# Own chunk's attention scores: seven two-part levels and a plain diagonal become three four-part levels and a joint diagonal, in 32-column quadrants

## The edit

Levels now cut a block into four parts: 128 tokens into parts of 32 (level 0), 32 into 8 (level 1), 8 into 2 (level 2). Level 3 does the pairs of tokens and the diagonal in one: keys unscaled, queries unscaled for the diagonal and scaled by one step of decay for the neighbour. The products of a level have 32 stationary columns (8 for sample tokens), and each writes into the quadrant of 32 PSUM partitions of its rows. The far blocks (level 0) are copied without a mask by ScalarE into `att`; levels 1 to 3 go by masks into `attq`, 32 wide, which ScalarE copies into the diagonal blocks of `att` at the end. The levels stand after items 9, 11 and 13 of M on TensorE, the last after `ya(1)`; on ScalarE `m_store(0)` and `m_store(2)` stand before the first exponential and before `rows_hi(8)`, and `m_store(4)` and `m_store(6)` before the exponentials of `dist` and `qb`.

```diff
-LEVELS = (64, 32, 16, 8, 4, 2, 1)
-SLEVELS = (4, 2, 1)
 QUAD = 32
-SMASKS = (0, HEADS * SLEN, HEADS * SLEN + HEADS * 4, HEADS * SLEN + 2 * HEADS * 4)
-N_MASK = len(LEVELS) * 64 + HEADS * SLEN + 3 * HEADS * 4
+NQ = CHUNK // QUAD
+LEVELS = (32, 8, 2, 1)
+LV = len(LEVELS)
+B8 = OWN // SLEN
+KEPT = (0, 3, 9, 13)
+RUNS8 = ((0, 24), (24, 16), (40, 8))
+RUNS2 = ((0, 6), (6, 4), (10, 2))
+N_MASK = 3 * 48 + 2 * HEADS * 12
...
-        dist = [at(f"dist{n}", [P, HEADS, OWN], F32, o_kT + 2176 * n) for n in range(2)]
-        qk = [at(f"qk{n}", [P, HEADS, OWN], F32, o_kT + 2176 * (2 + n)) for n in range(2)]
-        qb = at("qb", [P, HEADS, OWN], F32, o_kT + 2176 * 4)
-        att = at("att", [P, HEADS, CHUNK], F32, o_kT + 2176 * 5)
-        masks = at("lmask", [P, N_MASK], U16, o_kT + 2176 * 5 + 2048)
-        lmask = masks[:, 0:len(LEVELS) * 64].rearrange("p (l n) -> p l n", n=64)
-        assert 2176 * 5 + 2048 + 2 * N_MASK <= PT * 512 * 4
+        lev = [at(f"lev{n}", [P, HEADS * OWN + HEADS * B8 * 12], F32, o_kT + 5440 * n) for n in range(2)]
+        att = at("att", [P, HEADS, CHUNK], F32, o_kT + 5440 * 2)
+        attq = at("attq", [P, HEADS, QUAD], F32, o_kT + 5440 * 2 + 2048)
+        masks = at("lmask", [P, N_MASK], U16, o_kT + 5440 * 2 + 2560)
+        dist = at("dist", [P, HEADS, OWN], F32, o_kT)
+
+        def level_size(l):
+            return (96, CHUNK, OWN, 0)[l], (192, 192, B8 * 12, B8 * 12)[l]
+
+        def level_keys(l):
+            return lev[l % 2][:, 0:HEADS * level_size(l)[0]].rearrange("p (h n) -> p h n", h=HEADS)
+
+        def level_queries(l):
+            nk, nq = level_size(l)
+            return lev[l % 2][:, HEADS * nk:HEADS * (nk + nq)].rearrange("p (h n) -> p h n", h=HEADS)
+
+        qb = at("qb", [P, HEADS, OWN], F32, o_kT + 2176)
+        ktb = at("ktb", [P, HEADS, OWN], F32, o_kT + 5440)
+        assert 5440 * 2 + 2560 + 2 * N_MASK <= PT * 512 * 4
...
             def level(l):
-                pe.wait_ge(s["lev_qk"], l)
-                b = 2 + l % 2
+                pe.wait_ge(s["lev_qk"], l + 1)
+                b, src_k, src_q = 2 + l % 2, kown if l == 3 else level_keys(l), level_queries(l)
+                if l == 0:
+                    pe.wait_ge(s["r_tanh"], KT)
+                elif l == 1:
+                    pe.wait_ge(s["v_ok"], 4)
+                elif l == 2:
+                    pe.wait_ge(s["far_kept"], 1)
+                else:
+                    pe.wait_ge(s["lev_kept"], KEPT[1])
+                for h in range(HEADS):
+                    if l == 0:
+                        for i in range(NQ - 1):
+                            n = QUAD * (NQ - 1 - i)
+                            c0 = (0, 96, 160)[i]
+                            ins = pe.matmul(ps[QUAD * i:QUAD * (i + 1), b, h * P + P - n:(h + 1) * P], src_k[:, h, QUAD * i:QUAD * (i + 1)],
+                                            src_q[:, h, c0:c0 + n], start=True, stop=True)
+                    else:
+                        for g in range(NQ):
+                            ins = pe.matmul(ps[QUAD * g:QUAD * (g + 1), b, h * 48:(h + 1) * 48], src_k[:, h, QUAD * g:QUAD * (g + 1)],
+                                            src_q[:, h, 48 * g:48 * (g + 1)], start=True, stop=True)
                 if l >= 2:
-                    pe.wait_ge(s["lev_kept"], l - 1)
-                if l == 0:
-                    pe.wait_ge(s["bown_ok"], HEADS)
-                    pe.wait_ge(s["q_ok"], 2)
-                    pe.wait_ge(s["r_tanh"], KT)
-                    pe.wait_ge(s["v_ok"], 4)
                     for h in range(HEADS):
-                        pe.matmul(ps[:, 2, h * P:(h + 1) * P], kown[:, h, 0:CHUNK], qown[:, h, 0:CHUNK], start=True, stop=True)
-                    for h in range(HEADS):
-                        ins = pe.matmul(ps[QUAD * h:QUAD * h + SLEN, 3, 384:384 + SLEN], kown[:, h, CHUNK:OWN], qown[:, h, CHUNK:OWN],
+                        ins = pe.matmul(ps[QUAD * h:QUAD * h + SLEN, b, 192:204], src_k[:, h, CHUNK:OWN], src_q[:, h, 192:204],
                                         start=True, stop=True)
-                    ins.then_inc(s["lev_done"], 1)
-                    return
-                if l == 1:
-                    pe.wait_ge(s["lev_kept"], 1)
-                m = LEVELS[l - 1]
-                src = qk[l % 2]
-                for h in range(HEADS):
-                    late = src[:, h, 0:CHUNK].rearrange("p (n w m) -> p n w m", w=2, m=m)[:, :, 1, :]
-                    ins = pe.matmul(ps[:, b, h * 64:(h + 1) * 64], src[:, h, 0:CHUNK], late, start=True, stop=True)
-                if m in SLEVELS:
-                    for h in range(HEADS):
-                        late = src[:, h, CHUNK:OWN].rearrange("p (n w m) -> p n w m", w=2, m=m)[:, :, 1, :]
-                        ins = pe.matmul(ps[QUAD * h:QUAD * h + SLEN, b, 256:256 + SLEN // 2], src[:, h, CHUNK:OWN], late, start=True, stop=True)
                 ins.then_inc(s["lev_done"], 1)
 
...
             for j in range(PT, 2 * PT):
-                level(j - PT)
                 m_item(j)
+                if j >= PT + 2:
+                    if (j - PT) % 2 == 0:
+                        level((j - PT) // 2 - 1)
...
-            level(LV)
+            level(LV - 1)
+            pe.wait_ge(s["r_tanh"], KT)
             for h in range(3):
                 state(h)
             pe.wait_ge(s["kt_ok"], 1)
-            ktb = qk[0]
-            pe.wait_ge(s["lev_kept"], LV + 1)
+            pe.wait_ge(s["lev_kept"], KEPT[LV - 1])
             turn(lambda h: ktb[:, h, 0:CHUNK], CHUNK, HEADS, s["ktr_done"], 3)
             state(3)
...
+            pe.wait_ge(s["att_ok"], 1)
...
             def level_exp(l):
-                m = LEVELS[l]
-                n = CHUNK if m > SLEVELS[0] else OWN
                 act.wait_ge(s["lev_d"], l + 1)
-                v = dist[l % 2][:, :, 0:n].rearrange("p h (n w m) -> p h n w m", w=2, m=m)
-                act.activation(v[:, :, :, 0, :], v[:, :, :, 0, :], ACT.Exp, scale=-1.0 / GATE_NORM)
-                act.activation(v[:, :, :, 1, :], v[:, :, :, 1, :], ACT.Exp, scale=1.0 / GATE_NORM).then_inc(s["lev_e"], 1)
+                if l == 3:
+                    e = level_queries(3).rearrange("p h (n w) -> p h n w", w=12)[:, :, :, 8:12]
+                else:
+                    e = lev[l % 2][:, 0:HEADS * sum(level_size(l))]
+                act.activation(e, e, ACT.Exp, scale=1.0 / GATE_NORM).then_inc(s["lev_e"], 1)
+
+            def far_out():
+                act.wait_ge(s["lev_done"], 1)
+                act.wait_ge(s["att_zero"], 1)
+                for i in range(NQ - 1):
+                    rows = slice(QUAD * i, QUAD * (i + 1))
+                    src = ps[rows, 2, :].rearrange("p (h n) -> p h n", h=HEADS)[:, :, QUAD * (i + 1):CHUNK]
+                    ins = act.activation(att[rows, :, QUAD * (i + 1):CHUNK], src, ACT.Copy)
+                ins.then_inc(s["far_kept"], 1)
 
             values_turned(0)
             values_turned(1)
             rows_hi(7)
+            m_store(0)
+            m_store(2)
             level_exp(0)
             rows_hi(8)
-            m_store(0)
-            m_store(2)
             level_exp(1)
             rows_hi(9)
-            level_exp(2)
             rows_hi(10)
             values_turned(2)
+            far_out()
+            rows_hi(11)
+            level_exp(2)
+            rows_hi(12)
+            rows_hi(13)
             level_exp(3)
-            rows_hi(11)
-            level_exp(4)
-            rows_hi(12)
-            level_exp(5)
-            rows_hi(13)
+            m_store(4)
+            m_store(6)
             act.wait_ge(s["qb_d"], 1)
+            act.activation(dist[:, :, :], dist[:, :, :], ACT.Exp, scale=1.0 / GATE_NORM).then_inc(s["kt_e"], 1)
             act.activation(qb[:, :, :], bown[:, :, :], ACT.Exp, scale=1.0 / GATE_NORM).then_inc(s["qb_e"], 1)
             act.activation(dlast[:, :, 0:1], bown[:, :, CHUNK - 1:CHUNK], ACT.Exp, scale=1.0 / GATE_NORM)
             act.activation(dlast[:, :, 1:2], bown[:, :, OWN - 1:OWN], ACT.Exp, scale=1.0 / GATE_NORM).then_inc(s["dlast_ok"], 1)
-            level_exp(LV - 1)
-            m_store(4)
-            m_store(6)
-            act.wait_ge(s["kt_d"], 1)
-            act.activation(dist[0][:, :, :], dist[0][:, :, :], ACT.Exp, scale=1.0 / GATE_NORM).then_inc(s["kt_e"], 1)
+            act.wait_ge(s["lev_kept"], KEPT[LV - 1])
+            for g in range(NQ):
+                rows = slice(QUAD * g, QUAD * (g + 1))
+                ins = act.activation(att[rows, :, rows], attq[rows, :, :], ACT.Copy)
+            ins.then_inc(s["att_ok"], 1)
 
...
-            def halves(ap, m):
-                return ap.rearrange("p h (n w m) -> p h n w m", w=2, m=m)
+            def blocks(ap, n):
+                return ap.rearrange("p h (n w) -> p h n w", w=n)
+
+            def runs(l):
+
+                if l == 0:
```

(163 more changed lines are left out.)

## The program it belongs to

```python
b = jnp.cumsum(gc, axis=2)                          # log decays, g / GATE_NORM
diff = b[:, :, :, None, :] - b[:, :, None, :, :]
decay = jnp.exp(jnp.where(causal[:, :, None], diff, -jnp.inf))
att = jnp.einsum('bhtd,bhsd,bhtsd->bhts', qc, kc, decay)
o = (jnp.einsum('bhts,bhsv->bhtv', att, vc)
     + jnp.einsum('bhtd,bhdv->bhtv', qc * jnp.exp(b), S))
```

## The kernel as it stood

| What | Value |
|---|---|
| Time, median of 3 runs | 401.17 us (400.2 to 401.53) |
| Profiled execution, slowest core (core 2), span | 408.4 us |
| Spans of the 8 cores in it | 401.0 to 408.4 us |
| Mean granted TensorE clock, core 2 | 0.959 |
| PE, VectorE, ScalarE, GpSimd busy | 388.6, 242.6, 200.0, 86.3 us |
| Stretch 299.15 to 303.10 us: granted clock | 0.57 |
| Stretch 303.10 to 326.00 us: PE busy, granted clock | 22.90 of 22.90 us, 1.00 |
| Wait of PE for the store of M after its first half, cores 0, 4, 7, 2 | 0.5, 1.7, 1.2, 2.8 us |

### Profiler output for the unedited kernel

How to read it: one execution, slowest core, us unless ns; L and a number is a source line. 1 busy time by engine, 2 the same in 40 slices (tenths; PEclk the granted TensorE clock), 3 DMA queues, 4 the chain that set the end, 5 groups by cost and what they waited for, 6 DMA issues and landing times.

```text
span 408.4 us, 6360 instructions; the slowest of 8 cores (401.0 to 408.4 us)
## 1 busy us (share of the span) xinstructions
PE 388.6 (95%) x2601; PEld 369.8 (91%) x2601; DVE 242.6 (59%) x392; ACT 200.0 (49%) x270; POOL 86.3 (21%) x52
## 2 busy tenths in 40 slices
PE   1899999999999999999999999999979999999994
PEld 1689999999999999999999999998858898899993
DVE  5768783849584769485576758666466530253212
ACT  4695652299541596912896514965443111300031
POOL 0000304202712005502017201465533200000000
PEclk9999999999999999999999999999989989988988
DMA  7991264314363152170152456511596075799201
GB/s 187 330 326 39 103 171 152 102 33 139 103 158 113 53 154 104 27 246 24 41 169 104 108 164 217 172 51 52 113 279 215 0 227 240 216 314 379 76 0 56
DMA packets 21246, 58.77 MB, mean 144 GB/s; under 512 B 2304, under 2 KB 7424, under 8 KB 21216
## 3 DMA queue, kind: packets, MB, share of 16 engines
q1 hardware_dynamic: 21216, 58.35, 45.9%
HBM read 56.71 MB, written 1.64 MB: 143 GB/s over the span
## 4 chain that ended last, share of the span: by engine, by line
PE 80%; ACT 8%; DMA 4%; DVE 3%; issue 3%; POOL 1%; SPq 0%; DVEq 0%; ACTq 0%
PE ps L517 29%; PE ps L485 14%; PE ps L486 13%; PE ps L487 13%; PE ps L772 4%; DMA xraw<-in_x_prefix 3%; DMA rowraw<-in_x_rows 2%; PE ps L712 1%; PE ps L569 1%; DVE ti L1367 1%; POOL rowhl L459 1%; ACT whi L859 1%; ACT L956 1%; ACT L982 1%; DVE ti L1359 1%
## 5 line engine op out<-in xcount | busy, mean ns | idle before, releaser
L485 PE MATMUL ps<-xa,whi 128*128 128x344 f32 x288 | 94.1, 327 | 0.8 <-DVE wlo L1217 0.8
L486 PE MATMUL ps<-xa,whi 128*128 128x344 f32 x288 | 92.7, 322 | 0.0
L487 PE MATMUL ps<-xa,wlo 128*128 128x344 f32 x288 | 92.7, 322 | 0.0
L517 PE MATMUL ps<-xn,raw 128*128 128x136 f32 x640 | 80.1, 285 | 0.0
L517 PEld LDWEIGHTS ps<-xn,raw 128*128 128x128 f32 x640 | 78.8, 195 | 0.4 <-ACT pads L1026 0.3
L485 PEld LDWEIGHTS ps<-xa,whi 128*128 128x128 f32 x288 | 55.1, 191 | 1.7 <-DVE wlo L1217 1.2
L486 PEld LDWEIGHTS ps<-xa,whi 128*128 128x128 f32 x288 | 55.0, 191 | 0.2 <-issue 0.2
L487 PEld LDWEIGHTS ps<-xa,wlo 128*128 128x128 f32 x288 | 55.0, 191 | 0.0
L435 POOL TENSOR_TENSOR wlo<-raw,whi 128x1024 fp32r<-128x1024 f32 x10 | 26.5, 2652 | 115.8 <-ACT whi L859 115.8
L1331 DVE SCALAR_TENSOR_TENSOR xc<-xbuf,vec,xc 128x1024 f32<-128x1024 f32 (+1 forms) x48 | 35.8, 814 | 0.0
L485 PE MATMUL ps<-xa,rowhl 128*128 128x512 f32 x56 | 24.0, 429 | 3.5 <-ACT xf L1019 2.8
(11 more groups left out here) (236 smaller groups left out, 710.2 us busy)
## 6 DMA issues: line engine op xcount, KB each, us to landing
raw<-in_w_tiles SPq DMA_DIRECT2D x72, 512.0 KB, 7.3
lraw<-in_w_tiles SPq DMA_DIRECT2D x16, 512.0 KB, 8.1
xraw<-in_x_prefix SPq DMA_DIRECT2D x4, 896.0 KB, 14.6
rowraw<-in_x_rows SPq DMA_DIRECT2D x14, 256.0 KB, 3.3
graw<-in_w_gates SPq DMA_DIRECT2D x8, 128.0 KB, 3.4
xraw<-in_x_own SPq DMA_DIRECT2D x1, 544.0 KB, 5.8
xf<-in_x_own SPq DMA_DIRECT2D x1, 544.0 KB, 6.6
out_y<-xf SPq DMA_DIRECT2D x2, 272.0 KB, 2.6
```

Source lines behind the costliest of these rows:

```text
L485: pe.matmul(dst, wh, mh, start=first, stop=False)
L486: pe.matmul(dst, wh, ml, start=False, stop=False)
L487: return pe.matmul(dst, wl, mh, start=False, stop=last)
L517: ins = pe.matmul(ps[:, bank, c0:c0 + OWN], w[:, k, :], operand[:, k, :], start=k == 0, stop=k == KT - 1)
```

## On the chip

Run time went down by 1.0%.

The changed kernel takes 397.2 us (median of 4 runs, 396.6 to 398.5), the kernel before 401.05 us. The ratio is 0.990, 95% interval 0.9867 to 0.9933. Forecast were 397.0 us, in a range of 393.3 to 400.3 us.

What follows compares the result with a forecast made beforehand. TensorE was taken to set the time in this stretch. The profiled core had 13 us removed and 7 us added, short-wait cores gained 2 to 4 us; 4.2 us was taken, giving 397.0 us, range 393.3 to 400.3.

Steps and rivals of the forecast that it cites:

- The products save about 5 us: TensorE, level products: old scores of about 8.5 us go, four levels of 0.8 us (3.2 us in all) come.
- The estimate of 0.8 us a level: TensorE, new levels: 12 to 20 overlapping quadrant products each, estimated from four of 256 columns taking 0.55 us.
- M's store no longer waits behind the splitting of a row: End of M's first half: first store no longer behind a row that waited 2.28 us for DMA; TensorE had waited 2.84 us.
- Row 8 is ready some 2 us late: Next row after M's stores: first level's exponentials, with 1.28 us table load, delay its splitting some 2 us past TensorE's need.
- Another 0.7 us goes where a row waits for the far block's copy and where VectorE stores late: M's second half: another 0.7 us may go to a row behind the far block's copy and VectorE's late store.
- VectorE and ScalarE get less work in sum: VectorE and ScalarE, whole change: less work in sum; no size given.
- New idle stretches halve the clock: TensorE behind the new waits: clock halves as the old wait did; part of the 402.5 us case.
- the way to 402.5 us: Strongest opposite case: idle stretches halve the clock and VectorE's small operations hold up a level; slower by over 0.3%: 0.07.
- A core with a short wait before gains 2 to 4 us: Cores whose wait at M's half was short before: gain of only 2 to 4 us.
- 13 removed, 7 added: Profiled core, sum of the terms: 13 us removed and 7 us added.
- the slowest core sets the time, so 4.2 us: Whole kernel: the slowest core sets the time, so a gain of 4.2 us was taken.

Runs made afterwards that it cites:

- second profile: The kernel before, unchanged, profiled once more: 437.35 us in the first run, 402.56 us (a single execution) in the repeat.

## Looking back

### Why the prediction was right, and what its terms hid

The stretch that counts runs from the end of M's first half to the first state product: items 7 to 13 of M (12 products of TensorE each, on one row of x that ScalarE splits first), two output tiles and all levels. The main cause of the gain is the price of the level products on TensorE, which works without a pause in this stretch but for a few waits. The old seven levels and the diagonal took about 8.5 us: 7 x 0.90 us, 3 x 0.35 us for sample products, 1.2 us for the diagonal. The new four take 3.1 us: 0.78 us for the far level, 3 x 0.47 us, 2 x 0.05 us for sample products and 4 x 0.20 us of change-over. That is 5.4 us less on every core. Two runs bear it out. With the new levels alone, the store of M left in its old place, the kernel took 396.83 us, as little as with the whole change (397.2 us). With the new products issued twice it took 1.6 us more, and the stretch of a core at full clock 1.8 us more, so they lie on the path. 397.2 us instead of 401.05 us is 3.9 us, not 5.4 us, because the change also opens waits. On a core that kept full clock and had waited only 0.45 us before, the waits in the stretch grew to 3.07 us (0.65 us for the store, 2.13 and 0.29 us for rows), and it gained 1.9 us, from 32.1 to 30.2 us.

Point by point, each step of the prediction first:

- **The products save about 5 us.** Right: 5.4 us. The estimate of 0.8 us a level, from four quadrant products of 256 columns that took 0.55 us together, came out as 0.77 us with the change-over in it.
- **M's store no longer waits behind the splitting of a row.** Right: the wait for the store is 0.65 us on all cores, where it was 0.5 to 3.1 us. As a term of the gain it was real for the old levels only: with the store moved and the old levels kept the kernel took 398.12 us, 3.0 us less than before. With the new levels the same move changed 396.83 us into 397.2 us, nothing that the runs can tell from zero. So the two halves of the change do not add up: the new levels alone gave 4.3 us, the moved store alone 3.0 us, both together 3.9 us. Either one shortens what the slowest core lost. The prediction put both in one sum and did not say so.
- **Row 8 is ready some 2 us late.** Right: 2.13 us. This is what takes the most back. With the first exponential put ahead of the store, into a time when ScalarE waited for the end of M's first half anyway, this wait vanished on seven of eight cores (on the eighth it was 1.07 us, as the row landed late), the one for the store grew from 0.65 to 1.4 us, and the kernel took 395.13 us, 2.1 us less. With row 8 merely put ahead of both exponentials a wait of about 1.4 us turned up at item 9, and the kernel took 396.26 us.
- **Another 0.7 us goes where a row waits for the far block's copy and where VectorE stores late.** Nearly: item 11 waited 0.29 us for its row on most cores, and its first product took 0.50 us instead of 0.23 us. No wait for VectorE's store showed.
- **VectorE and ScalarE get less work in sum.** Wrong, it did not fall: VectorE was busy for 240.5 to 243.4 us after the change and 237.4 to 243.2 us before it, ScalarE for 201.9 to 202.3 us and 200.1 to 200.4 us. It cost nothing in the sum, as no level made TensorE wait.
- **New idle stretches halve the clock (named, together with levels held up by VectorE, as the way to 402.5 us).** The first half of it happened: on 4 of 8 cores seven or eight products took 0.43 us instead of 0.23 us, 1.4 to 1.6 us. The old kernel lost as much or more in the same way (below), so it did not turn the sign.
- **A core with a short wait before gains 2 to 4 us, the profiled one 6 us net (13 removed, 7 added), and the slowest core sets the time, so 4.2 us.** That the slowest core sets the time held, both sizes were too high. (In the profile that the forecast was made from, one core beside the slowest waited 2.0 us for the store; the 0.5 to 1.7 us given for the others leave it out.) Cores that waited only 0.5 us before had stretches of 32.1 us; after the change stretches are 30.2 to 32.2 us, so such a core gains 0 to 2 us. The slowest stretch went from 37.4 to 32.2 us, by 5.2 us. The time moved by less, since not every execution of the old kernel has so slow a core: in the 14 executions of it beside the later runs that took under 405 us the slowest core's span was 397.4 to 400.8 us, with 399.2 us in the middle, and in the four of the changed kernel 394.8 to 396.7 us. The 4.2 us were picked between two sizes, not added up, so that they came within 0.4 us of the measured 3.9 us is in part luck.

The old kernel's slowest core, seen in its second profile: row 8's transfer took 7.21 us, ScalarE split the row before it stored M, TensorE waited 3.0 us, and then did its next item at half clock, 5.5 us for 12 products that take 2.8 us at full clock. Another core waited as long at full clock and did the stretch in 34.7 us; one with a wait of 0.5 us did it in 32.1 us, this one in 37.4 us. The clock's share, 2.7 us, is as large as the wait's, 2.6 us.

What stays open: why a core's clock falls behind such a wait at one time and not at another, what makes single rows land late, and whether the smaller mask transfer (132 KB before) brings row 8 in earlier; none of these was tried.

### What to carry to other kernels

When every core runs the same program and the slowest sets the time, look at the stretch core by core: a change that brings 0 to 2 us on a core with a short wait can bring 5 us on the slowest. Cheap products do not shorten a stretch by their full price: they also uncover what they stood in front of, here the store (the old diagonal covered 1.2 us of it), the splitting of the next row, and single rows that land late (waits of 0.9 to 1.4 us on one core of the changed kernel and on two cores each with row 8 or the first exponential moved ahead; with the old levels no item waited for its row). Put a table load and the first exponential where their engine waits anyway, not between a store and the operand that the bottleneck wants next.

### What the runs showed of the hardware

- Products of 32 stationary columns in four quadrants overlap: 16 products of 48 moving columns (32 records) took 0.47 us together, the second time in a row 0.35 us; four full-width products of 64 columns took 0.84 us.
- The same wait of TensorE leaves the clock alone on one core and halves it on another: 2.13 us in the changed kernel (granted clock 1.00 on core 4, 0.88 and 0.78 in two windows on core 0), 3.0 us in the kernel before (1.00 on core 5, 0.52 on core 1), and, with the new levels and the store left in its old place, 1.94 us at full clock on one core and 1.95 us with half clock behind it on another. With waits of at most 1.45 us, as with row 8 ahead of both exponentials or the first exponential ahead of the store, no core fell in the stretch.
- The first product behind a wait takes 0.47 to 0.50 us where one in a stream takes 0.23 us, so a wait costs about a quarter of a microsecond more than the waits' view says.
- The table load took 1.28 us and the exponential followed at once (289.56 and 290.85 us). The Trainium skill, "ScalarE: Activation LUTs", What ACT_TABLE_LOAD costs, gives about 1283 ns, and the trace agrees; its further 1380 ns of drain did not show here.
